# Solve stages of an RWKV-7 scan: products of both heads issued in turn over four quadrants of the array

**Profile.** One profiled execution on the slowest core, in us unless ns is written; L12 is line 12 of the kernel. 1 busy time (PEld: TensorE's weight loads), 2 busy tenths in 40 slices (PEclk: granted clock), 3 DMA queues, 4 the chain that ended last, 5 costly groups with the idle time before them and its releaser, 6 DMA issues.

```text
span 2244.1 us, 60516 instructions; the slowest of 8 cores (2221.9 to 2244.1 us)
## 1 busy us (share of the span) xinstructions
PE 1843.9 (82%) x24395; PEld 1118.4 (50%) x24395; DVE 1206.4 (54%) x3006; ACT 1357.3 (60%) x3463; POOL 885.4 (39%) x1755
## 2 busy tenths in 40 slices
PE   2887778778998986799888888788888898779986
PEld 1465445665554563455444454454544556445554
DVE  2554566344557565365465465554556655554544
ACT  2455666676666674666555656666656567556662
POOL 1442344444445532444344432343344343344431
PEclk9998999779999998899898888998989999999998
DMA  8358445995545557455453628534634445644463
GB/s 169 58 93 164 70 72 105 142 147 91 95 87 95 93 90 150 60 94 82 73 95 60 128 56 158 85 72 76 113 68 77 100 85 96 102 91 83 77 105 102
DMA packets 100044, 216.41 MB, mean 96 GB/s; under 512 B 43161, under 2 KB 45362, under 8 KB 99734
## 3 DMA queue, kind: packets, MB, share of 16 engines
q0 software_dynamic: 50336, 168.05, 45.9%
q1 hardware_dynamic: 49430, 44.49, 7.9%
HBM read 364.69 MB, written 15.86 MB: 170 GB/s over the span
## 4 chain that ended last, share of the span: by engine, by line
PE 54%; ACT 14%; DVE 13%; issue 10%; POOL 5%; DMA 4%; DVEq 0%; SPq 0%; ACTq 0%; POOLq 0%
PE ps L192 41%; PE ps L195 9%; PE ps L198 4%; DVE s_dense L218 3%; ACT s_XZY L204 2%; ACT L201 2%; ACT s_R L201 2%; ACT s_dense L201 2%; DVE s_M L218 1%; DVE s_Mst L218 1%; DVE s_xt L218 1%; ACT s_xnb L201 1%; DMA mv<-s_dense 1%; POOL s_yM L215 1%; DVE s_R L224 1%
## 5 line engine op out<-in xcount | busy, mean ns | idle before, releaser
L192 PE MATMUL ps<-s_xnT,s_ring 128*128 128x256 bf16 (+1 forms) x4384 | 924.2, 349 | 49.4 <-DVE s_dense L218 25.6
L192 PEld LDWEIGHTS ps<-s_xnT,s_ring 128*128 128x128 bf16 x4384 | 396.7, 102 | 265.5 <-issue 64.3
L204 ACT CAST s_XZY<-ps 128x384 bf16<-128x384 f32 (+3 forms) x960 | 334.0, 393 | 155.9 <-PE ps L192 154.4
L234 POOL DMA_DIRECT2D s_ring<-wall x288 | 166.8, 580 | 553.6 <-PE ps L192 541.8
L195 PE MATMUL ps<-s_XZY 64*64 64x128 bf16 (+1 forms) x2624 | 199.4, 219 | 58.6 <-POOL s_XZY L215 29.4
L201 ACT ACT_TABLE_LOAD x147 | 188.6, 1283 | 80.1 <-PE ps L192 52.1
L195 PEld LDWEIGHTS ps<-s_XZY 64*64 64x64 bf16 x2624 | 141.8, 110 | 172.9 <-ACT s_XZY L204 78.2
L218 DVE SCALAR_TENSOR_TENSOR s_dense<-s_dense,ps 128x512 f32<-128x512 f32 (+1 forms) x168 | 109.8, 654 | 185.0 <-ACT s_dense L201 117.5
L201 ACT ACTIVATE s_dense<-ps 128x512 f32<-128x512 f32 (+3 forms) x208 | 117.1, 569 | 122.0 <-PE ps L192 107.7
L195 PE MATMUL ps<-s_XZY,s_i64b 64*64 64x64 bf16 x2624 | 183.1, 194 | 0.0
L192 PE MATMUL ps<-s_XZY 64*64 64x64 bf16 x2080 | 154.8, 196 | 0.0
(11 more groups left out here) (264 smaller groups left out, 4334.5 us busy)
## 6 DMA issues: line engine op xcount, KB each, us to landing
s_ring<-wall POOLq DMA_DIRECT2D x288, 512.0 KB, 6.4
s_xt<-xall SPq DMA_DIRECT2D x34, 512.0 KB, 9.1
y<-s_xt SPq DMA_DIRECT2D x17, 512.0 KB, 4.0
s_R<-ck POOLq DMA_DIRECT2D x16, 512.0 KB, 8.6
s_R<-cv POOLq DMA_DIRECT2D x8, 512.0 KB, 10.3
s_dense<-cv POOLq DMA_DIRECT2D x8, 512.0 KB, 10.9
s_dense<-rdd SPq DMA_DIRECT2D x16, 256.0 KB, 6.9
s_R<-swkv SPq DMA_DIRECT2D x16, 256.0 KB, 6.2
```

Of the source, the lines that this page charges most:

```text
L192: return self.put(self.e.matmul(out, lhsT, rhs, start=start, stop=stop))
L204: return self.put(self.e.copy(out=out, in_=in_))
L234: return self.e.dma_start(out=out, in_=in_)
```

**Timings so far.**

- time, median of 3 runs: 2255.09 us (2245.09 to 2313.74)
- profiled execution, its own time: 2245.22 us
- span of its slowest core (core 7): 2244.1 us
- spans of the 8 cores: 2221.9 to 2244.1 us
- granted TensorE clock, core 7: 0.926
- TensorE busy: 1843.9 us (82%), 24395 matmuls
- ScalarE busy: 1357.3 us (60%)
- VectorE busy: 1206.4 us (54%)
- GpSimd busy: 885.4 us (39%)
- chain that ended last, by engine: PE 54%, ACT 14%, DVE 13%, issue 10%, POOL 5%, DMA 4%

**Reference program.**

```python
def _wkv_step(S, inp):
    r, w, k, v, kk, a = inp
    sa = jnp.einsum('bhvk,bhk->bhv', S, kk)
    S = (S * w[:, :, None, :] - sa[..., None] * (kk * a)[:, :, None, :]
         + v[..., None] * k[:, :, None, :])
    o = jnp.einsum('bhvk,bhk->bhv', S, r)
    return S, o
...
    s_final, o = lax.scan(_wkv_step, wkv_state.astype(jnp.float32), seq)
```

**Change tried.** In the stages of `turned` (k = 1 to 4 of six, 1 and 2 of three) head 1 writes its result to the other half of the partitions, so that each chunk of head 1 moves from half x to half 1 - x and back in the next stage; with an even number of such stages it ends where it began. Head 0 stays on the diagonal quadrants. In those stages the four pairs of head and x of a group G take the four quadrants, and their products are issued in turn instead of head after head. Both heads are issued together at the later planned place of the two, after both casts of the stage before, and one signal for both heads replaces one per head. The products of `WT` after the last stage are also issued in turn over the four quadrants. Number, sizes and operands of the matmuls are as before, and so are the casts, each of which now waits for the common signal.

```diff
--- before.py
+++ after.py
@@ -1060,29 +1060,34 @@
                     q = 2 * h + G
                     ins = mm(S3[HS(x), q * 64:q * 64 + 64], K.SBK[HS(x), h, G, 128:192], K.tok[HS(x), G, 3, HS(h)])
         ins.then_inc(S["pe_sc"].up((g, "lv")), 1)
+        turned = [k for k in range(1, NK)][:(NK - 1) // 2 * 2]
         for k in range(NK):
+            yield stage_at(k) + 0.6
             for h in range(2):
-                yield stage_at(k) + 0.6 * h
                 if k == 0:
                     E.wait_ge(S["act_sc"], (g, "y", h))
                 else:
                     E.wait_ge(S["act_sc"], (g, "xy", k - 1, h))
                     if k == 1:
                         E.wait_ge(S["pool_sc"], (g, "z1", h))
-                for G in range(nG):
-                    for x in range(2):
-                        q, o = 2 * h + G, SH[h][HS(x), G * 192:G * 192 + 192]
-                        X = K.SBK[HS(x), h, G, 0:64] if k == 0 else K.XZY[HS(x), q, 0:64]
-                        Y = K.XZY[HS(x), q, 128:192]
-                        if k == 0:
-                            mm(o[:, 0:64], Y, X)
-                        else:
-                            z0 = 0 if k < NK - 2 else 64
-                            E.mm_open(o[:, z0:128], Y, K.XZY[HS(x), q, z0:128], True, False)
-                            ins = E.mm_open(o[:, 64:128], K.i64b[HS(x), :], K.XZY[HS(x), q, 64:128], False, True)
-                        if k < NK - 1:
-                            ins = mm(o[:, 128:192], X, Y)
-                ins.then_inc(S["pe_sc"].up((g, "x", k, h)), 1)
+            odd = len([q for q in turned if q < k]) % 2
+            quads = [(h, (x + h * odd) % 2, (x + h * odd + h * (k in turned)) % 2) for h in range(2) for x in range(2)]
+            z0 = 0 if k < NK - 2 else 64
+            for G in range(nG):
+                for h, xi, xo in quads:
+                    o, q = SH[h][HS(xo), G * 192:G * 192 + 192], 2 * h + G
+                    if k == 0:
+                        mm(o[:, 0:64], K.XZY[HS(xi), q, 128:192], K.SBK[HS(xi), h, G, 0:64])
+                    else:
+                        E.mm_open(o[:, z0:128], K.XZY[HS(xi), q, 128:192], K.XZY[HS(xi), q, z0:128], True, False)
+                if k > 0:
+                    for h, xi, xo in quads:
+                        ins = E.mm_open(SH[h][HS(xo), G * 192 + 64:G * 192 + 128], K.i64b[HS(xi), :], K.XZY[HS(xi), 2 * h + G, 64:128], False, True)
+                if k < NK - 1:
+                    for h, xi, xo in quads:
+                        X = K.SBK[HS(xi), h, G, 0:64] if k == 0 else K.XZY[HS(xi), 2 * h + G, 0:64]
+                        ins = mm(SH[h][HS(xo), G * 192 + 128:G * 192 + 192], X, K.XZY[HS(xi), 2 * h + G, 128:192])
+            ins.then_inc(S["pe_sc"].up((g, "x", k)), 1)
         if not u.sample:
             E.wait_ge(S["act_sc"], (g, "lv"))
             if g >= 1:
@@ -1094,11 +1099,12 @@
             of_values(u, 1)
         E.wait_ge(S["act_sc"], (g, "xy", NK - 1, 0))
         E.wait_ge(S["act_sc"], (g, "xy", NK - 1, 1))
-        for x in range(2):
-            for G in range(nG):
+        for G in range(nG):
+            for x in range(2):
                 for h in range(2):
                     ins = mm(SH[x][HS(h), G * 64:G * 64 + 64], K.tok[HS(x), G, 0, HS(h)], K.XZY[HS(x), 2 * h + G, 64:128])
-            ins.then_inc(S["pe_sc"].up((g, "wt", x)), 1)
+                if G == nG - 1:
+                    ins.then_inc(S["pe_sc"].up((g, "wt", x)), 1)
 
     def scan(u):
         g, par, j = u.g, u.par, u.j
@@ -1601,7 +1607,7 @@
         for k in range(NK):
             for h in range(2):
                 yield stage_at(k) + 0.3 + 0.6 * h
-                E.wait_ge(S["pe_sc"], (g, "x", k, h))
+                E.wait_ge(S["pe_sc"], (g, "x", k))
                 dst = K.XZY[:, 2 * h:2 * h + nG, :]
                 src = SH[h][:, 0:192 * nG].rearrange("p (a t) -> p a t", t=192)
                 if k == 0:
```

**Outcome.** New time over old: 1.0144, so slower.

| | before | after |
|---|---|---|
| time, median of 6 runs | 2253.20 us | 2279.24 us (2275.34 to 2288.94) |
| ratio, with its 95% interval | 1 | 1.0144 (1.0124 to 1.0164) |
| span of the slowest core in the profiled execution | 2244.1 us | 2274.6 us |

Two of the six runs of the kernel before fell in the chip's slower state, in which the cores of a die take longer at a lower clock (2297.26 and 2313.74 us); they are in its median, and not in the ratio. The other four have a median of 2248.2 us, so the kernel became slower by 1.4%, about 31 us; 2235 us had been forecast.

A forecast was written before the change was run, and what follows sets the result against it. The prediction took TensorE as mostly the bound where the change acts. Saved issue time of 42 us, plus 1 in the sample units, less 22 of added waiting, gave about 20 us less: 2235 us, range 2195 to 2272 us.

The forecast's parts named there:

- Where it acts: Between two stages: TensorE mostly the bound, with about 1.0 us of dense products, inside which the casts finish.
- What is saved: Issue time of a stage's 24 matmuls, 14 instead of 20 ns each: 0.65 us a unit, 42 us.
- The little that was expected of the WT products: Products after the last stage: a little saved, not sized alone, counted within the 0.65 us a unit.
- What is added: Between TensorE and ScalarE: waiting, as head 0 cannot start after its own cast; 0.35 us a unit, 22 us.
- The forecast's way to the other side: ScalarE's other work ahead of casts: five stages lose 0.25 us more, about 2310 us; slower by over 2%: 0.08.

**Why the prediction was wrong.**

The change issues the products of both heads in one go over four quadrants, behind one common gate: TensorE waits for the inputs of both heads before the first product of a stage, and one signal tells ScalarE of both. The prediction was 2235 us, about 20 us faster, and the time became 2279 us, slower by a ratio of 1.0144.

**Where it acts: half right.** The prediction held that TensorE is mostly the bound between the stages, with about 1.0 us of dense products covering the casts. In the kernel before that is so: TensorE's first product of stage 1 came more than 0.13 us after its own inputs were ready in 92% of the units. But this slack existed because head 0 could start on its own cast.

**What is saved: close.** The prediction put the saving at 0.65 us a unit. From the transposes to the WT products a unit became 0.48 us longer with 1.20 us more idle time of TensorE, so the work under way shrank by 1.20 - 0.48 = 0.72 us, although the clock was lower. The 24 products of a stage take 0.23 us from first to last weight load instead of 0.5 us, 10 ns a matmul and not the 14 ns that was taken as their pace from products of 128 columns (16 of the 24 have 64). The little that was expected of the WT products did not come: their weight loads take 0.14 us from first to last in both kernels. The Trainium skill, TensorEngine Tiling (Array Packing), section Tiling Modes, says that different tiles can run weight loads and matmuls in parallel; this trace agrees (0.23 us against 0.5).

**What is added: the step that failed.** The prediction put the added waiting at 0.35 us a unit; it was 1.20 us (2.40 against 1.19). The mechanism was named, the term was sized too small by more than three times, and that turned the sign: 42 + 1 us saved less 22 us was forecast, and about 46 us saved (0.72 x 64) less 77 us (1.20 x 64) came. The largest parts are 0.51 us between stages 0 and 1, 0.36 us between stages 2 and 3 and 0.22 us ahead of stage 0. The Trainium skill, TensorEngine Tiling (Array Packing), section Performance Considerations, says that after a fourfold speedup of TensorE the copy out of PSUM may become the bottleneck. Here, with products at twice the pace, the idle time that ScalarE's casts end ahead of the first products rose from 26.0 to 86.6 us. But it was 29.7 us with the same moved halves and each head on its own wait in every stage, and 72.0 us with the gate and the slower pace of the two diagonal quadrants, so the common gate made most of it, and not the pace of the products.

**The main cause of the measured outcome: the common gate of both heads in stage 1.** With stage 1 alone issued and signalled head after head again, and all else as changed, the kernel took 0.9992 (0.9966 to 1.0017) of the time of before, against 1.0144 with the gate. (That edit puts back the wait, the order and the signal of stage 1 together; their shares are open.) Stage 1 is where head 1's inputs come late: in the unit read, its cast stands behind another activation (0.48 us), and its Z is a GpSimd product that stands behind one of 0.72 us. Under the gate, head 0's products wait for them too: stage 1's first product came 7.20 us after the transposes before and 7.97 us in the changed kernel. So ScalarE, which had begun head 0's cast at 7.83 us, began at 8.50 us, and the casts of stage 1 ended 0.45 us later (9.40 against 8.95 us). This delay is carried on to the end of the solve, 0.48 us a unit. Both inputs bear on it. Head 1's cast was what stage 1 waited for in 62% of the units and the Z in 35%. Sorted by which of the two came last, and compared unit by unit with the kernel before, stage 1 began 0.53 us later and the solve became 0.43 us longer in the 321 units where it was the cast; in the 191 where it was the Z it is 1.15 and 0.58 us. So the Z's units, 37% of all, carry 45% of the loss. And with ScalarE's two casts of a stage put next to each other, all else as changed, the ratio fell to 1.0089 (1.0061 to 1.0117), 12 us of the 31. A run with GpSimd's Z placed earlier was not made.

**Where the gain of the other stages went.** In the joint stages 2 to 5 the saved issue time came back as waiting for both casts: with only stage 1 taken out of the joint issue, a unit was 0.07 us longer than before and had 0.60 us more idle time. Head after head on four quadrants in every stage gave 0.9971 (0.9950 to 0.9992); with stage 1 alone taken out of the joint issue, 0.9992; with stages 0 to 2 taken out, 0.9989. The intervals of these three overlap, so they are not told apart. The two casts take 0.86 us and follow ScalarE's other work, and no faster products shorten that. The quadrants are not at fault: the common gate on the two diagonal quadrants alone took 1.0257 (1.0222 to 1.0291), so under the gate the four quadrants gave back about 25 us.

**The clock.** TensorE's granted clock fell with the change, from a median of 0.928 on both dies to 0.911 and 0.914. It is no sufficient cause: with stages 0 and 1 issued and signalled head after head it was as low (0.914 and 0.917), at a ratio of 1.0016. It goes along with the waits: in the changed kernel 14.9 stretches at 1.2 GHz a core begin between the starts of stage 0 and stage 3, and 9.8 before. Units that ran at 2.4 GHz in both kernels (309 of 512 over the eight cores) became 0.24 us longer from transposes to WT products, the others 0.84 us, so by estimate about half of the 31 us (0.24 x 64 = 16 us) is waiting at full clock. The rest was not taken apart from the clock. With the gate of stage 1 taken away the whole loss went, though the clock came back only in part (0.919 and 0.920).

**The forecast's way to the other side**, 0.25 us more in each of five stages and 2310 us, had the mechanism and the sign, but went too far (2279 us came), with the loss spread evenly rather than set in stage 1.

**What to carry to other kernels.**

Two chains that take turns on two engines hide each other's latency, and a gate that joins them gives that away: the joined stage starts at the later input and ends its first result later. Before joining, list every input of both chains at each stage, with what stands ahead of it on its engine, and price the stage with the latest one; faster work on the engine that then waits does not make up for it (here it gave back about 25 of some 58 us). The quadrants of the array can be had without the join, by moving one chain's operands and leaving each its own wait and signal; here that alone gave a ratio of 0.9971.

**What the runs showed of the hardware.**

- Four quadrants took both heads' products in turn at twice the pace of two: 24 products (8 of 128 columns, 16 of 64) in 0.23 us from first to last weight load, and 0.49 us in the same order on two. Two row halves wrote into one PSUM bank, on different partitions, in both kernels.
- By the records, matmuls of one quadrant start ahead of earlier ones of another. In the kernel before, three products of half 0 are issued ahead of the first of half 1, yet that one starts 10 ns after the first of half 0. With head after head on four quadrants, head 1's first two products started at 997.99, ahead of head 0's last six, which are issued before them; the halves that the operands lie in brought part of the gain without an order in turn.
- The faster issue did not raise TensorE's clock: stretches at 1.2 GHz took 323 us of a core's span before and 399 us in the changed kernel, as its pauses grew.
